# Right side and u of one chunk folded into two wide levels of the next, in a chunked RWKV-7 recurrence on TensorE

## The chip, the cores and the metric

One core of a Trainium2 chip runs the whole program. The metric is the device time of one execution in microseconds; the time of a kernel is the median of several runs.

## The reference

A decoder trunk of two layers (512 tokens, 1024 channels, float32): token mixer, cross-attention into 256 memory tokens, and a mixture of 32 SwiGLU experts. The mixer of the first layer is RWKV-7, and its recurrence is what the change touches. Per head (16 heads of 64 channels) a 64x64 state S is carried over the tokens:

```
def step(S, inp):
    r_t, d_t, k_t, v_t, kk_t, akk_t = inp
    s_kk = jnp.einsum('bhvk,bhk->bhv', S, kk_t)
    S = S * d_t[:, :, None, :] - s_kk[..., None] * akk_t[:, :, None, :] + v_t[..., None] * k_t[:, :, None, :]
    return S, jnp.einsum('bhvk,bhk->bhv', S, r_t)
```

The second layer's mixer is block-sparse attention. The rest of the program is not changed.

## The kernel before

The kernel is written engine by engine: each engine has a queue of its own in program order, and semaphores connect them. There is no planner; the order is written out by hand.

The recurrence works in chunks of 64 tokens, so there are 8 chunks (CH). The 16 heads are two groups g of 8 heads; a head pair lies on the two halves of the 128 partitions, so a group has 4 pairs (GP, index q) and two halves (h). All matmuls of the recurrence are 64x64: a "diagonal" tile reads the partitions of one half and writes the same half, an "off-diagonal" one writes the other half. A group has four PSUM banks (ps[4g] to ps[4g+3]).

For a chunk c, the steps are: `prepare` (VectorE) scales keys and values by decay and growth, which ScalarE makes in `exponentials`; `ahead_b` and `ahead_k` (TensorE) make the Gram matrices and turned copies; `masked_b` and `masked_k` (VectorE) mask them, which gives X, T, Bn, N and K. Then (1 - X) is inverted by squaring: Y is X transposed, and in `square` with i = 0 to 3 TensorE makes Y squared on off-diagonal tiles (64 columns, line 2242) and X squared beside Y's product with T on diagonal tiles (64 columns for i = 0, 128 otherwise, line 2243). ScalarE evicts Y in `power_out`, by `crossed` (two instructions of 64 partitions, line 946, each to the other half of the partitions); VectorE evicts X (line 1538) and adds to T (line 1540) in `level`. `last_square` and `times` with 4 and 5 end T. With T the chunk is solved: `right_side` makes N v + a S (line 2176), ScalarE evicts it whole (line 967), `solved` makes u = T times it (line 971 evicts it), and `out_and_state` makes the output and the state's update (lines 2291 and 2294), which VectorE adds to S in `state_on`.

Two chunks are in flight. In iteration c, TensorE's queue has for both groups, one after the other: square 0 of c; right side of c-1; square 1 of c; u of c-1; square 2 of c; output and state of c-1; square 3 of c with ahead_b of c+1; last square and T's product 4 of c; ahead_k of c+1; T's product 5 of c. ScalarE and VectorE follow with evictions in the order of `chunk_steps`, which also numbers the steps for the waits (`wait_pe`, `wait_act`, `wait_dve`). TensorE waits in `square` for Y (ScalarE) and for X and T (VectorE). In iteration 6 ScalarE also makes the squares and root of the memory's norm (`mem_std`, lines 920 and 923). SyncE loads the memory and mx_wkv (lines 624 and 626) once the last `kappa` of both groups is made. After the recurrence TensorE, SyncE and VectorE wait for the last counts of both groups.

Of the kernel before, what the change touches and what calls it, by code (L numbers as in the profile page):

```python
# [129 lines left out]
def chunk_steps(g):  # L130
# [5 lines left out]
    act += of(0, "decay", "growth", "bt", "kt", "y0")  # L136
    dve += of(0, *prep, "x0", "t0", "bn", "n", "k")
    for c in range(CH + 1):
        behind, ahead = (lambda *steps: of(c - 1, *steps)), (lambda *steps: of(c + 1, *steps))
        pe += of(c, "xy1") + behind("rhs") + of(c, "xy2") + behind("u") + of(c, "xy3") + behind("s", "o")  # L140
        pe += of(c, "xy4") + ahead("gram_b", "turned") + of(c, "y5", "t5") + ahead("y0", "gram_k") + of(c, "t6")
        act += of(c, "y1") + (ahead("decay", "growth") + behind("rhs") if g == 0 else behind("rhs") + ahead("decay", "growth"))
        act += of(c, "y2") + behind("u") + of(c, "y3")
        act += behind("o") + of(c, "y4") + ahead("bt") + of(c, "y5") + ahead("kt", "y0")
# [6 lines left out]
def trunk(nc, x_in, mem, positions, ln_mix, ln_mem, ln_memkv, ln_ffn, rw_mu, rw_w0, rw_w1, rw_w2, rw_a0, rw_a1,  # L151
# [3 lines left out]
    with ctx:  # L155
# [640 lines left out]
        def _(act):  # L796
# [164 lines left out]
            def power_out(g, c, i):  # L961
                wait_pe(act, g, c, f"xy{i}")
# [16 lines left out]
            for g in range(2):  # L979
                beta_out(g, 0)  # L980
                kappa_out(g, 0)
            for g in range(2):
                y0_out(g, 0)
            for c in range(CH + 1):
                if c < CH:
                    for g in range(2):
                        power_out(g, c, 1)
                for g in range(2):
                    if c + 1 < CH:
                        exponentials(g, c + 1)  # L990
                    if c:
                        if g == 0:
                            right_side_out(0, c - 1)
                            right_side_out(1, c - 1)
                if c < CH:
                    for g in range(2):
                        power_out(g, c, 2)
                if c:
                    for g in range(2):
                        solved_out(g, c - 1)  # L1000
                if c < CH:
                    for g in range(2):
                        power_out(g, c, 3)
# [3 lines left out]
                if c < CH:  # L1007
                    for g in range(2):
                        power_out(g, c, 4)
                    if c + 1 < CH:  # L1010
                        for g in range(2):
                            beta_out(g, c + 1)
                    for g in range(2):
                        wait_pe(act, g, c, "y5")
                        A(y_of(g, c, 5), half_bank(g, 1), ACT.Copy).then_inc(act_done[g], 1)
                    if c + 1 < CH:
                        for g in range(2):
                            kappa_out(g, c + 1)
                        for g in range(2):
                            y0_out(g, c + 1)  # L1020
# [161 lines left out]
        def _(dve):  # L1182
# [372 lines left out]
            for c in range(CH + 1):  # L1555
                if c < CH:
                    for g in range(2):
                        level(g, c, 0)
                    for i in range(1, 3):
                        if c + 1 < CH:  # L1560
                            prepare(i - 1, c + 1)
# [5 lines left out]
                if c < CH:  # L1567
                    for g in range(2):
                        level(g, c, 3)
# [3 lines left out]
                    for g in range(2):  # L1573
                        level(g, c, 4)
# [3 lines left out]
                    for g in range(2):  # L1578
                        level(g, c, 5)
# [395 lines left out]
        def _(pe):  # L1975
# [194 lines left out]
            def each_head(dst, width, *terms):  # L2170

                for q in range(GP):
# [510 lines left out]
```

## Time and profile before

| | |
|---|---|
| median of 3 runs | 2271.04 us (2268.97 to 2273.46) |
| the profiled execution | 2267.94 us, span 2266.1 us |
| mean granted clock of TensorE | 0.956 of full speed |
| recurrence: first to last of the squares of line 2242 | 235.9 to 416.8 us |
| busy share over the span | TensorE 85%, VectorE 38%, ScalarE 20%, GpSimd 9% |

The profile is of one execution on the core. Times in rows are microseconds from the span's start, and ns where noted. PE is TensorE's matmuls, PEld its weight loads, DVE VectorE, ACT ScalarE, POOL GpSimd, SP SyncE. L2242 is line 2242 of the kernel. "<-" behind an instruction names what it reads from, and in a wait the engine that it waited for; "issue" is time in which the engine waited for nothing that the profile shows.

### The profile page before, as it was taken

What the parts mean: (1) busy time and instruction counts of PE and PEld (TensorE: products, weight loads), DVE (VectorE), ACT (ScalarE), POOL (GpSimd) and SP (SyncE); (2) the same over time, 40 slices, a digit from 0 to 9 for tenths busy, and PEclk for the clock granted to TensorE, in tenths of its full rate; (3) what the DMA queues carried; (4) which work ended last, traced back from release to release, by engine and by line L of the source; (5) the groups of instructions that cost most, each with busy time, mean ns of one, the idle gap of its engine ahead of it and who ended that gap; (6) DMA issues with size and microseconds to landing.
All of it is one profiled execution on the core that took longest, in us unless ns stands there. A gap on an engine that the chain in (4) does not pass through costs nothing.

```text
span 2266.1 us, 32620 instructions
## 1 busy us (share of the span) xinstructions
PE 1936.4 (85%) x13644; PEld 1041.9 (46%) x13644; DVE 853.0 (38%) x1608; ACT 453.8 (20%) x1103; POOL 193.1 (9%) x234
## 2 busy tenths in 40 slices
PE   6999787899997887777876999999997888887773
PEld 5843777756744232232323445556845222322221
DVE  6755766674463110001003565751465111000003
ACT  2043666411211010000002005611112000000001
POOL 1000221010001111111110000000000111111110
PEclk9999999999998999999998999999998999999897
DMA  4210002213248999999994222024246999999995
GB/s 150 95 55 0 13 5 97 77 40 109 78 189 316 403 404 403 404 402 410 403 406 150 74 74 75 20 74 149 78 186 239 393 406 402 407 406 405 399 408 213
DMA packets 115936, 510.86 MB, mean 225 GB/s; under 512 B 21552, under 2 KB 22712, under 8 KB 99424
## 3 DMA queue, kind: packets, MB, share of 16 engines
q1 hardware_dynamic: 104688, 492.15, 56.0%
q0 software_dynamic: 10880, 16.81, 2.3%
q8 instruction: 96, 1.57, 0.3%
q14 instruction: 32, 0.26, 0.0%
q10 hardware_dynamic: 240, 0.07, 0.0%
HBM read 503.73 MB, written 24.12 MB: 233 GB/s over the span
## 4 chain that ended last, share of the span: by engine, by line
PE 62%; DMA 21%; DVE 8%; SPq 4%; issue 3%; ACT 3%; ACTq 0%; POOLq 0%; DVEq 0%
DMA big<-in_moe_w 20%; PE ps L2595 12%; PE ps L2051 12%; PE ps L2047 9%; PE ps L2624 4%; SPq L525 4%; PE ps L2030 2%; PE ps L2243 2%; PE ps L2128 2%; PE ps L2396 1%; PE ps L2494 1%; PE ps L2506 1%; PE ps L2357 1%; PE ps L2017 1%; PE ps L2402 1%
## 5 line engine op out<-in xcount | busy, mean ns | idle before, releaser
L2595 PE MATMUL ps<-big 128*64 128x512 f32 x2048 | 469.6, 612 | 61.3 <-DMA big<-in_moe_w 59.7
L2595 PEld LDWEIGHTS ps<-big 128*64 128x64 f32 x2048 | 160.3, 141 | 321.1 <-issue 306.5
L2624 PE MATMUL ps<-big 128*64 128x512 f32 x1024 | 266.5, 668 | 31.9 <-ACT big L1166 31.9
L2051 PE MATMUL ps<-big 128*128 128x512 f32 x672 | 289.9, 593 | 0.6 <-DVE big L1247 0.6
L1905 DVE SCALAR_TENSOR_TENSOR big<-big,ps 128x256 f32<-128x256 f32 x64 | 27.0, 421 | 511.5 <-ACT big L1159 511.5
L2047 PE MATMUL ps<-big 128*128 128x256 f32 x896 | 196.9, 383 | 6.3 <-DVE big L1389 6.3
L2051 PEld LDWEIGHTS ps<-big 128*128 128x128 f32 x672 | 127.5, 190 | 159.7 <-issue 158.3
L2047 PEld LDWEIGHTS ps<-big 128*128 128x128 f32 x896 | 172.4, 193 | 30.1 <-issue 6.5
L1896 DVE TENSOR_TENSOR big<-ps,gain_ffn 128x512 f32<-128x512 f32 x66 | 45.6, 691 | 367.3 <-PE ps L2630 367.3
L2624 PEld LDWEIGHTS ps<-big 128*64 128x64 f32 x1024 | 79.3, 150 | 177.8 <-issue 146.2
L1159 ACT ACTIVATE big<-ps 128x256 f32<-128x256 f32 x64 | 24.5, 383 | 555.0 <-PE ps L2595 555.0
L761 POOL DMA_INDIRECT scratch<-h_rows,big x34 | 33.0, 971 | 1168.6 <-DVE big L1881 775.9
L946 ACT ACTIVATE big<-ps 64x256 f32<-64x256 f32 x256 | 96.8, 378 | 63.5 <-PE ps L2243 35.8
L2606 PE MATMUL ps<-ident,big 128*128 128x128 f32 x128 | 28.0, 301 | 87.6 <-DVE big L1908 87.6
L1170 ACT ACTIVATE big<-ps 128x512 f32<-128x512 f32 x64 | 38.2, 597 | 285.6 <-PE ps L2624 270.4
L1274 DVE TENSOR_TENSOR big<-ps,big 128x512 f32<-128x512 f32 x112 | 70.6, 683 | 37.9 <-PE ps L2051 37.9
L2606 PEld LDWEIGHTS ps<-ident,big 128*128 128x128 f32 x128 | 12.8, 140 | 142.4 <-DVE big L1908 142.4
L768 POOL DMA_INDIRECT y_rows<-big x64 | 63.9, 998 | 76.8 <-ACT big L1170 59.2
L761 POOL DMA_INDIRECT big<-h_rows,big x34 | 32.7, 962 | 392.2 <-ACT big L1170 356.9
L2243 PE MATMUL ps<-big 64*64 64x128 f32 (+1 forms) x1024 | 62.8, 261 | 2.1 <-issue 2.1
L2128 PE MATMUL ps<-big 128*128 128x512 f32 x128 | 57.7, 608 | 4.6 <-DVE big L1408 4.6
L1308 DVE TENSOR_TENSOR big<-ps,big 128x512 f32<-128x512 f32 x64 | 41.9, 686 | 51.8 <-PE ps L2047 51.8
(351 smaller groups left out, 2423.7 us busy)
## 6 DMA issues: line engine op xcount, KB each, us to landing
big<-in_moe_w SPq DMA_DIRECT2D x182, 2048.0 KB, 33.6
big<-in_rw_wrkv SPq DMA_DIRECT2D x12, 1024.0 KB, 5.0
big<-in_mx_wkv SPq DMA_DIRECT2D x12, 1024.0 KB, 5.0
big<-in_moe_w SPq DMA_DIRECT2D x12, 1024.0 KB, 27.4
big<-in_mb_wqkv SPq DMA_DIRECT2D x12, 1024.0 KB, 6.5
big<-in_mx_wq SPq DMA_DIRECT2D x8, 1024.0 KB, 6.3
big<-in_mx_wo SPq DMA_DIRECT2D x8, 1024.0 KB, 5.0
big<-in_moe_w SPq DMA_DIRECT2D x16, 512.0 KB, 6.9
```

The source lines that it names most:

```text
L525: sp.dma_start(w13[b][:, s], src.rearrange("o p k n -> (o p) k n")).then_inc(e_w[l][3 * b + s], 16)
L761: pool.indirect_dma_start(hg[b], None, h_rows[l], bass.IndirectOffsetOnAxis(ap=idx_rows[0:BR, n_block:n_block + 1], axis=0), bounds_check= ...
L768: pool.indirect_dma_start(y_rows[l], bass.IndirectOffsetOnAxis(ap=idx_y[:, n_block:n_block + 1], axis=0), y[b], None, bounds_check=4 * T - ...
L946: ins = A(dst[to], src[at], ACT.Copy, scale=scale)
L1274: ins = V.tensor_tensor(x[:, t, cols], bank(s + (m, i))[:], x[:, t, cols], ALU.add)
L1896: V.tensor_tensor(hgT[b], ps[b][:].rearrange("p (k j) -> p k j", k=KT), gain, ALU.mult).then_inc(rowsT_out[l], 1)
L2047: ins = mm(d[:, j * 256:(j + 1) * 256], lhsT=quarter(w)[:, k, at], rhs=acts[:, k], start=k == 0, stop=k == 3)
L2051: ins = mm(d[:], lhsT=acts[:, k, i * P:(i + 1) * P], rhs=quarter(w)[:, k], start=k == 0, stop=k == 3)
L2128: ins = mm(d[:], lhsT=tiles(RE, KT)[:, k, t * P:(t + 1) * P], rhs=w[:, k, :], start=k == 0, stop=k == KT - 1)
L2243: ins = mm(ps[4 * g + 2][r, q * P:q * P + wide.stop * L], lhsT=Y[r, q], rhs=XT[r, q, wide].rearrange("p s t -> p (s t)"), start=True, stop ...
L2595: ins = mm(ps[2 + b][half * BR:(half + 1) * BR, :], lhsT=hgT[b][:, k], rhs=w13[set_][:, :, k, half * 256:(half + 1) * 256], start=k == 0, ...
L2624: ins = mm(ps[5 + b][half * BR:(half + 1) * BR, :], lhsT=hT[b][:, c0:c0 + BR], rhs=w2[set_][:, f, half * HB:(half + 1) * HB], start=f == 0 ...
```

## The change

The right side and u of chunk c-1 are no longer units of their own. `level_and_right_side` interleaves the right side, matmul by matmul, with the squares of i = 1, and `level_and_solved` interleaves u with those of i = 3. Both are written on off-diagonal tiles (`across`), so ScalarE evicts them by `crossed`. Y's last squaring also goes to off-diagonal tiles and is interleaved with T's product 4 in the new `last_square`; `power_out` evicts it crossed. The order of units changes: output and state of c-1 now stand behind i = 3; ahead_b of c+1 stands behind the last square, and ahead_k behind T's product 5. ScalarE's and VectorE's orders follow; `kappa_out` now stands behind `y0_out` of each group.

```
-        pe += of(c, "xy1") + behind("rhs") + of(c, "xy2") + behind("u") + of(c, "xy3") + behind("s", "o")
-        pe += of(c, "xy4") + ahead("gram_b", "turned") + of(c, "y5", "t5") + ahead("y0", "gram_k") + of(c, "t6")
+        pe += of(c, "xy1") + behind("rhs") + of(c, "xy2", "xy3") + behind("u") + of(c, "xy4") + behind("s", "o")
+        pe += of(c, "y5", "t5") + ahead("gram_b", "turned") + of(c, "t6") + ahead("y0", "gram_k")
...
+        act += of(c, "y1") + ahead("decay", "growth") + of(c, "y2")
+        act += behind("rhs") + of(c, "y3") if g == 0 else of(c, "y3") + behind("rhs")
+        act += behind("u") + of(c, "y4") + behind("o") + of(c, "y5") + ahead("bt", "y0", "kt")
...
-        dve += of(c, "x3", "t3") + behind("s_add", "s") + of(c, "x4", "t4")
-        dve += ahead("x0", "t0", "bn") + of(c, "t5") + ahead("n", "k") + of(c, "t6")
+        dve += of(c, "x3", "t3", "x4", "t4") + behind("s_add", "s") + of(c, "t5")
+        dve += ahead("x0", "t0", "bn") + of(c, "t6") + ahead("n", "k")
...
             def right_side_out(g, c):
                 wait_pe(act, g, c, "rhs")
-                A(groups[g]["rhs"], half_bank(g, 3), ACT.Copy).then_inc(act_done[g], 1)
+                crossed(groups[g]["rhs"], half_bank(g, 3)).then_inc(act_done[g], 1)
 
             def solved_out(g, c):
                 wait_pe(act, g, c, "u")
-                A(groups[g]["u"], half_bank(g, 3), ACT.Copy).then_inc(act_done[g], 1)
+                crossed(groups[g]["u"], half_bank(g, 3)).then_inc(act_done[g], 1)
...
+                if c < CH:
+                    power_out(0, c, 2)
+                if c:
+                    right_side_out(0, c - 1)
+                if c < CH:
+                    power_out(1, c, 2)
+                    power_out(0, c, 3)
+                    power_out(1, c, 3)
+                if c:
+                    right_side_out(1, c - 1)
                 for g in range(2):
                     if c:
...
+                        solved_out(g, c - 1)
+                    if c < CH:
+                        power_out(g, c, 4)
                 if c:
                     for g in range(2):
                         out_out(g, c - 1)
                 if c < CH:
                     for g in range(2):
...
+                        power_out(g, c, 5)
+                if c + 1 < CH:
                     for g in range(2):
...
+                        beta_out(g, c + 1)
+                    for g in range(2):
+                        y0_out(g, c + 1)
+                        kappa_out(g, c + 1)
...
+            def square(g, c, i, q, h):
+
+                r, other = halves[h]
+                XT, Y = groups[g]["XT"][c % 2], y_of(g, c, i)
+                mm(ps[4 * g + 1][other, q * L:(q + 1) * L], lhsT=XT[r, q, 0], rhs=Y[r, q], start=True, stop=True)
+                n = 2 if i else 1
+                return mm(ps[4 * g + 2][r, q * P:q * P + n * L], lhsT=Y[r, q],
+                          rhs=XT[r, q, 0:n].rearrange("p s t -> p (s t)"), start=True, stop=True)
+
+            def across(g, q, h, *terms):
+
+                r, other = halves[h]
+                for i, (lhs, rhs) in enumerate(terms):
+                    ins = mm(ps[4 * g + 3][other, q * L:(q + 1) * L], lhsT=lhs[r, q], rhs=rhs[r, q], start=i == 0,
+                             stop=i == len(terms) - 1)
+                return ins
...
+            def right_side_terms(g, c):
+
+                b = groups[g]
+                return (b["N"][c % 2], chunk_of(v_all, g, c)), (b["ar"][c % 3][:, :, 0], b["S"])
+
+            def level_and_right_side(g, c):
+
+                if c < CH:
+                    ready_level(g, c, 1)
+                if c:
+                    if c > 1:
+                        wait_act(pe, g, c - 2, "o")
+                        wait_dve(pe, g, c - 2, "s")
+                    wait_dve(pe, g, c - 1, "k")
+                for q in range(GP):
+                    for h in range(2):
+                        if c:
+                            a = across(g, q, h, *right_side_terms(g, c - 1))
+                        if c < CH:
+                            ins = square(g, c, 1, q, h)
...
+            def level_and_solved(g, c):
+
+                b = groups[g]
+                if c < CH:
+                    ready_level(g, c, 3)
+                if c:
+                    wait_act(pe, g, c - 1, "rhs")
+                    wait_dve(pe, g, c - 1, "t6")
+                for q in range(GP):
+                    for h in range(2):
+                        if c:
+                            a = across(g, q, h, (b["Tm"][(c - 1) % 2], b["rhs"]))
+                        if c < CH:
+                            ins = square(g, c, 3, q, h)
...
+            def last_square(g, c):
+
+                X, Y, Tm = groups[g]["X"][c % 2], y_of(g, c, 4), groups[g]["Tm"][c % 2]
+                wait_act(pe, g, c, "y4")
+                wait_dve(pe, g, c, "t4")
                 for q in range(GP):
                     for r, other in halves:
...
+                        y = mm(ps[4 * g + 1][other, q * L:(q + 1) * L], lhsT=X[r, q], rhs=Y[r, q], start=True, stop=True)
+                        t = mm(ps[4 * g + 2][r, q * P + L:(q + 1) * P], lhsT=Y[r, q], rhs=Tm[r, q], start=True, stop=True)
...
             for c in range(CH + 1):
                 if c < CH:
                     for g in range(2):
...
+                        level(g, c, 0)
+                for g in range(2):
+                    level_and_right_side(g, c)
                 if c < CH:
                     for g in range(2):
...
+                        level(g, c, 2)
+                for g in range(2):
+                    level_and_solved(g, c)
                 if c:
                     for g in range(2):
                         out_and_state(g, c - 1)
                 if c < CH:
                     for g in range(2):
...
+                        last_square(g, c)
+                    if c + 1 < CH:
+                        for g in range(2):
                             ahead_b(g, c + 1)
                     for g in range(2):
...
+                        last_times(g, c)
                     if c + 1 < CH:
                         for g in range(2):
                             ahead_k(g, c + 1)
```

## Rows read from the trace of the kernel before

**Rows 1.** The page: head, and engine busy time (share of the span) with instructions.

```profile
span 2266.1 us, 32620 instructions
...
PE 1936.4 (85%) x13644; PEld 1041.9 (46%) x13644; DVE 853.0 (38%) x1608; ACT 453.8 (20%) x1103; POOL 193.1 (9%) x234
```

**Rows 2.** One line's instructions: count, ns min/median/max, first and last start.

```profile
L2242 PE MATMUL ps<-big x1024: 212/219/268, 235.9 to 416.8; 64*64 64x64 f32 x171
```

**Rows 3.** By stretches: PE, PEld, DVE, ACT, POOL busy us, clock, DMA share, GB/s.

```profile
245.00:376.00 131.00, 111.21 (x4314) 105.05 (x4309) 87.39 (x236) 87.13 (x238) 28.10 (x23) 1.00 0.02 5
281.00:304.00 23.00, 19.72 (x785) 18.73 (x780) 15.46 (x45) 15.81 (x45) 5.07 (x4) 1.00 0.02 4
373.00:396.00 23.00, 14.25 (x585) 13.59 (x585) 11.59 (x33) 11.08 (x31) 5.16 (x4) 1.00 0.66 232
```

**Rows 4.** The chain of waits, 245 to 376 us: start us, us, what.

```profile
256.56 1.69 PE ps L2176 x58
...
266.04 0.99 issue
269.84 0.97 issue
...
285.66 0.46 PE ps L2243 x8
...
310.81 0.85 issue
314.54 0.63 issue
...
372.05 1.39 PE ps L2176 x46
```

**Rows 5.** Who waited for whom, 245 to 376 us: total us, times, longest.

```profile
PE ps L2242 <- issue: 3.1, 4, 1.2
...
PE ps L2261 <- issue: 1.9, 4, 0.7
PE ps L2242 <- DVE big L1540: 1.7, 5, 0.4
```

**Rows 6.** DMA queues, 245 to 376 us: packets, MB, share of 16 engines.

```profile
q8 instruction: 35, 0.57, 1.9%
```

**Rows 7.** ScalarE in order of time: start us, us, instruction, count.

```profile
296.61 0.66 ACT L1015 ACTIVATE big<-ps 128x256 f32<-128x256 f32 x2
297.30 3.14 ACT L946 ACTIVATE big<-ps 64x256 f32<-64x256 f32 x8
...
302.92 0.42 ACT L939 ACTIVATE big<-big 128x256 f32<-128x256 f32 x1
```

**Rows 8.** VectorE in order of time.

```profile
300.03 0.75 DVE L1540 TENSOR_TENSOR big<-ps,big 128x256 f32<-128x256 f32 x2
...
303.37 0.42 DVE L1506 TENSOR_TENSOR big<-big 128x252 f32<-128x252 f32 x1 [1.14 <-ACT big L939]
303.71 0.17 DVE L1507 COPY big<-big 128x4 f32<-128x4 f32 x1
303.78 0.42 DVE L1508 TENSOR_TENSOR big<-big 128x256 f32<-128x256 f32 x1
```

**Rows 9.** The chain of waits, 376 to 425 us.

```profile
384.63 3.52 issue
...
391.09 3.19 issue
...
395.70 0.38 ACT big L1015
...
399.27 2.19 ACT big L920 x4
401.48 1.28 ACT L923
...
404.58 0.39 ACT big L967
```

More of the change, by code:

```diff
@@ L135, in chunk_steps @@
     pe += of(0, "gram_b", "turned", "y0", "gram_k")
-    act += of(0, "decay", "growth", "bt", "kt", "y0")
+    act += of(0, "decay", "growth", "bt", "y0", "kt")
     dve += of(0, *prep, "x0", "t0", "bn", "n", "k")
@@ L980, in _ @@
                 beta_out(g, 0)
-                kappa_out(g, 0)
             for g in range(2):
                 y0_out(g, 0)
+                kappa_out(g, 0)
             for c in range(CH + 1):
@@ L1558, in _ @@
                         level(g, c, 0)
-                    for i in range(1, 3):
-                        if c + 1 < CH:
-                            prepare(i - 1, c + 1)
+                    if c + 1 < CH:
+                        prepare(0, c + 1)
+                    for g in range(2):
+                        level(g, c, 1)
+                    if c + 1 < CH:
+                        prepare(1, c + 1)
+                    for i in range(2, 4):
                         for g in range(2):
@@ L1568, in _ @@
                     for g in range(2):
-                        level(g, c, 3)
+                        level(g, c, 4)
                     if c + 1 < CH:
@@ L1573, in _ @@
                     for g in range(2):
-                        level(g, c, 4)
+                        level(g, c, 5)
                     if c + 1 < CH:
@@ L1577, in _ @@
                             masked_k(g, c + 1)
-                    for g in range(2):
-                        level(g, c, 5)
                 if c == CH - 2:
@@ L2226, in ahead_k, with ready_level @@
                 gram.then_inc(pe_done[g], 1)
-            def square(g, c, i):
-                b = groups[g]
-                XT, Y = b["XT"][c % 2], y_of(g, c, i)
+            def ready_level(g, c, i):
                 if i == 0:
@@ new lines, in across, with level @@
+            def across(g, q, h, *terms):
[4 more added lines that the diff above has]
+                return ins
+            def level(g, c, i):
+                ready_level(g, c, i)
+                for q in range(GP):
+                    for h in range(2):
+                        ins = square(g, c, i, q, h)
+                ins.then_inc(pe_done[g], 1)
@@ new lines, in level_and_solved @@
+            def level_and_solved(g, c):
[5 more added lines that the diff above has]
+                    wait_dve(pe, g, c - 1, "t6")
+                for q in range(GP):
+                    for h in range(2):
+                        if c:
+                            a = across(g, q, h, (b["Tm"][(c - 1) % 2], b["rhs"]))
+                        if c < CH:
+                            ins = square(g, c, 3, q, h)
+                if c:
+                    a.then_inc(pe_done[g], 1)
+                if c < CH:
+                    ins.then_inc(pe_done[g], 1)
@@ L2259, in times, with last_times @@
+                        t = mm(ps[4 * g + 2][r, q * P + L:(q + 1) * P], lhsT=Y[r, q], rhs=Tm[r, q], start=True, stop=True)
+                y.then_inc(pe_done[g], 1)
+                t.then_inc(pe_done[g], 1)
+            def last_times(g, c):
+                Y, Tm = y_of(g, c, 5), groups[g]["Tm"][c % 2]
+                wait_act(pe, g, c, "y5")
+                wait_dve(pe, g, c, "t5")
                 for q in range(GP):
@@ L2322, in _ @@
                     for g in range(2):
-                        square(g, c, 3)
-                        if c + 1 < CH:
+                        last_square(g, c)
+                    if c + 1 < CH:
+                        for g in range(2):
                             ahead_b(g, c + 1)
                     for g in range(2):
-                        last_square(g, c)
-                        times(g, c, 4)
+                        last_times(g, c)
                     if c + 1 < CH:
@@ L2331, in _ @@
                             ahead_k(g, c + 1)
-                    for g in range(2):
-                        times(g, c, 5)
             def mem_turned(l):
```

80 lines of the change are left out of this document (5 added, 75 removed).

## The prediction

> **What bounds the kernel now.** The page comes first [rows 1]: TensorE is busy 85% of 2266.1 us, so whatever shortens TensorE looks welcome. But the change touches the recurrence alone; its squares run from 235.9 to 416.8 us [rows 2]. The view by stretches [rows 3] shows 19.72 us of TensorE in a stretch of 23, at a granted clock of 1.00, with VectorE and ScalarE near 15.5: no engine is full. What are the missing 3 us? The chain of waits [rows 4] answers. It alternates between TensorE's matmuls and "issue", time in which TensorE waited for nothing that the profile shows. Over 245 to 376 us, TensorE's idle time put down to "issue" is 17.2 us (seven groups, the largest 3.1 and the smallest 1.9), that put down to other engines' results 2.3 us (three groups, the largest 1.7) [rows 5].
>
> The "issue" stalls are regular. In [rows 4] they end at 267.03 and 270.81, and at 311.66 and 315.17: 3.8 and 3.5 us apart, also where the code is in the middle of a unit. The DMA view has something of this rhythm [rows 6]: the queue of kind "instruction" brought 35 packets, 0.57 MB, in 131 us, so 16.3 KB every 3.74 us. In the same stretch TensorE has 4314 matmul and 4309 weight-load records, VectorE 236 and ScalarE 238 [rows 3]: 8623 over 35 packets are 246 to a packet, with TensorE's separate waits about 256 less a few missing. So the packets feed TensorE's unrolled code, and TensorE stalls at the seams. I read it as a loop: the next packet is asked for when the one before begins to run, and takes some 3.7 us, however fast the work is.
>
> That gives a floor. Every matmul of the code leaves two matmul and two weight-load records (line 2242 is 512 matmuls in the code, 1024 records in [rows 2]). A chunk has 384: 128 in the four levels, 16 for Y's last squaring, 32 for T's two products, 32 for the right side, 16 for u, 80 for output and state, 48 and 32 for the chunk ahead. That is 1536 instructions; with the 22 waits that ride on no weight load 1558, or 6.09 packets, 22.8 us. The right side starts at 256.56 us in one chunk and at 372.05 five chunks later [rows 4]: 23.1 us each. The floor is the period.
>
> A rule of the Trainium skill speaks against this reading. Its page "Runtime: NRT & Kernel Launch", section "Instruction fetch mechanics", has code come in 16 KiB blocks of 256 instructions, the next fetched while the current one runs, and the crossing mostly hidden because issue is slower than the fill. The trace agrees with the block, and not with the cost: 17.2 us of idle at the seams. By that rule the sum would be that of TensorE's work, the first rival below.
>
> **The change part by part.** *TensorE's work.* In [rows 4], 58 records of the right side (64 columns, two diagonal tiles) take 1.69 us, 58 ns for one on its tile; 8 records of 128 columns on two tiles take 0.46 us, 115 ns. For both groups the right side (32 records on each diagonal tile) is 1.87 us and a wide level (16 of 115 ns) 1.84. Together, each off-diagonal tile has 24 records of 64 columns per group, 1.40 us, above the diagonal's 0.92: 2.80 us for both, 0.91 saved. u (0.93 us) inside the other level: 16 records on an off-diagonal tile, 0.93 us per group, 0.91 saved. Y's last squaring beside T's product: 0.93 saved. That is 2.75 us in seven chunks and 0.93 in the first, 20 us. I cost it at nothing: there are 384 matmuls before and after, so 6.09 packets, and the floor covers the work. Without that cover the 20 us are real.
>
> *Waits.* The level that takes in the right side has five waits, the one with u four, the merged last square two, where the six units before had 2, 2, 2, 2, 2 and 1; the first of a unit rides on its weight load. That makes three separate waits more per group and chunk, 6 of 256 instructions: 0.09 us a chunk, 0.7 us in all.
>
> *ScalarE.* Right side, u and y5 now come from the other half of the partitions: two instructions of 64 partitions each, in place of one of 128. Eight halves take 3.14 us, 0.785 a pair; of two whole ones in 0.66 us the second starts about 0.28 after the first [rows 7]. Six evictions a chunk cost 0.5 us more, 3.0 us. ScalarE's busy time goes from 15.8 [rows 3] to about 18.8 us in 22.8: covered on average, not in every stretch.
>
> *The order.* Take the stretch from the end of ahead_k of group 0 (its y0 is in the bank) to the level i=2. Before, TensorE has there ahead_k of group 1, T's last products, and for both groups the first level, right side, level and u: 64+64+128+128+128+64 = 576 instructions, 2.25 packets, 8.4 us of cover. Behind y0, ScalarE needs y0, y0, y1, y1 (8 halves, 3.14 us) and decay (0.42 [rows 7]), then VectorE the five steps of prepare (0.34+0.07 by the starts in [rows 8], three more of 0.34: 1.43 us) and X and T of that level (0.75 for such a pair [rows 8]): 5.74 us, 2.7 to spare. After, T's last products have gone ahead of the stretch, TensorE has 64+128+256 = 448 instructions, 1.75 packets, 6.55 us. On ScalarE kappa_out now stands between the two y0 and behind the second: 12 halves, 4.71 us, then the same 0.42+1.43+0.75: 7.31 us. It is 0.8 us short. The level waits, all behind it in TensorE's queue waits, and if a seam follows the request for the next packet is late by as much. Elsewhere the floor still covers: from output to T's last products TensorE has 320+128+192+64 = 704 instructions, 10.3 us, against eight pairs on ScalarE (u, y4, out, y5), 6.3 us.
>
> The hand-over from chunk 6 to 7 is different: from 395.70 to 404.58 us ScalarE is the path already, since the squares and the root for the memory's norm (L920, L923) stand in its queue [rows 9]; two crossed y5 add 1.0 us. The two long stalls before it, 3.52 and 3.19 us [rows 9], fall where loads of mx_wkv pass at 232 GB/s [rows 3]; they are issued behind the last kappa, before and after. They hit two packets; one or three would be -2.7 or +2.7 us.
>
> Sum: 6 x 0.8 + 1.0 + 0.7 = 6.5 us. The profiled execution took 2267.94 us (span 2266.1), 3.1 below the median of the three runs: 2274.4 on its scale, 2277.5 on the median's, slower by 0.29%. Bounds: the 0.8 may be nothing where a packet has time to give (then +0.7 in all), or come at two more hand-overs, from level i=1 to 2 for group 1 and from 2 to 3, which lost the fillers between them: 7 x 2 x 0.8 = 11 us more. The end of the recurrence shifts all that follows one for one: the memory's transposes wait for both groups' last counts.
>
> **The rivals.** *TensorE's work counts.* If a packet's time shrank with the work, 20 us would come off: 2251 us. For it: 85% busy. Against it: idle at the seams, where the code has no wait. It decides once a packet lands before the one ahead of it has run. The rule of the skill's page above would have it so.
>
> *The floor takes all.* The 0.8 us are absorbed: +0.7, with the loads -2 to +3.4: 2271.7 us, no change. For it: a packet of 3.74 us has 111.21/35 = 3.18 us of busy TensorE now [rows 3], and 0.45 less after (2.75/6.09), so 1 us to give.
>
> *The hand-overs become the bound.* ScalarE's queue keeps its order, and the right side of group 0 now stands ahead of y2 of group 1. If each level waits for it, 6.5+11 us: 2288 us. For it: between the first two levels only the other group's 0.47 us covers a pair of 0.785. Against it: the same 1 us per packet.
>
> **How the numbers follow.** Forecast (3 to 12 us more) 0.45; floor takes all 0.25; TensorE's work counts 0.14; hand-overs bind 0.16. A measurement of this kernel tells about 0.2%, 4.5 us, from no change. Of the forecast's 0.45, 0.09 lies under that; of the floor's 0.25, 0.03 lies beyond it on either side. Slower 0.36+0.16+0.03 = 0.55; same 0.09+0.19 = 0.28; faster 0.14+0.03 = 0.17. The time is the forecast's, 2277.5. The range reaches down past the floor's case and its loads to 2264, so that most of the first rival is left out, and up to the third, 2288. The forecast's own range is 2274 to 2283.
>
> **What would show it.** Right: the instruction queue still at some 3.7 us a packet and 6.1 packets a chunk; TensorE's busy time in the recurrence 15 to 20 us less and its idle time up by more; waits of TensorE for L946 or L1540 ahead of the levels, above all i=2; ScalarE busy 18 to 19 of 23 us. Wrong: packets less than 3.4 us apart or chunks under 22 us (then the packet is no floor); or chunks as long as before without such waits (then the 0.8 us are absorbed); or loads that stall TensorE at another number of packets.

## The result, and the profile after

Seven runs of the changed kernel have a median of 2280.27 us (2277.58 to 2284.77), seven of the kernel before 2269.72 us (2265.75 to 2273.46). The ratio is 1.0050, 95% interval 1.0038 to 1.0061: the change costs about 11 us. The forecast was 6.5 us more, 2277.5.

The page of the profiled execution (2279.14 us), and a row of the squares, whose lines 2242 and 2243 are now 2231 and 2233:

```profile
span 2277.3 us, 32668 instructions
...
PE 1920.3 (84%) x13644; PEld 1032.3 (45%) x13644; DVE 850.1 (37%) x1608; ACT 473.9 (21%) x1151; POOL 192.5 (8%) x234
...
L2233 PE MATMUL ps<-big x1024: 213/269/473, 236.7 to 424.9; 64*64 64x128 f32 x128, 64*64 64x64 f32 x43
```

Against [rows 1], TensorE's records are the same 13644, its busy time is 16 us less, ScalarE has 48 instructions and 20 us more, and the span is 11.2 us longer. So work was taken off TensorE, and the time rose all the same. The stretches, in the columns of [rows 3], and the queue of the code, as in [rows 6]:

```profile
245.00:376.00 131.00, 100.18 (x4144) 91.66 (x4144) 82.14 (x230) 95.50 (x256) 29.27 (x24) 0.99 0.02 4
...
281.00:304.00 23.00, 16.95 (x737) 15.75 (x736) 13.96 (x40) 16.77 (x46) 4.93 (x4) 1.00 0.02 4
```

```profile
q8 instruction: 32, 0.52, 1.7%
```

8288 records of TensorE (matmuls and weight loads) came in 32 packets: 259 to a packet, where 246 were found before (one packet more or less at the ends of the stretch is 8 records in this number). A packet came every 4.09 us, where it was 3.74. Who waited for whom, 245 to 376 us (total us, times, longest):

```profile
PE ps L2203 <- issue: 4.7, 3, 1.7
PE ps L2240 <- ACT big L946: 4.4, 5, 0.9
PE ps L2329 <- issue: 3.9, 5, 1.6
PE ps L2240 <- issue: 3.0, 4, 0.9
...
PE ps L2231 <- ACT big L946: 1.8, 4, 0.9
...
PE ps L2231 <- DVE big L1537: 1.3, 3, 0.8
...
PE ps L2240 <- DVE big L1537: 0.8, 1, 0.8
```

L2240 is `across` (right side and u), and L946 is `crossed`. Eleven groups put down to "issue" sum to 22.0 us and five put down to results to 8.5; before, the sums were 17.2 and 2.3 [rows 5]. Both rose.

The traces also record each packet, and with that "issue" can be divided. In the kernel before, all 23 "issue" stalls of this stretch end 2.3 to 2.9 us after a packet of the queue of the code has started: they are seams between packets. In the changed kernel 21 of 25 do so (2.2 to 2.9 us), 19.0 us in all. The other four, 3.0 us, are those ahead of L2240 in the rows above. They end 3.2 to 3.8 us after a packet has started, and at each of them a semaphore wait of TensorE's sequencer ends (1.70, 1.70, 1.36 and 1.01 us), on VectorE's count of group 0.

Where in a chunk does TensorE wait? These are ScalarE in order of time and the chain of waits over the same stretch:

```profile
302.18 0.77 ACT L946 ACTIVATE big<-ps 64x256 f32<-64x256 f32 x2 [1.68 <-PE ps L2203]
303.87 4.72 ACT L946 ACTIVATE big<-ps 64x256 f32<-64x256 f32 x12 [0.92 <-PE ps L2180]
308.62 0.42 ACT L939 ACTIVATE big<-big 128x256 f32<-128x256 f32 x1
```

```profile
252.36 0.92 PE ps L2315 x24
...
303.89 0.36 ACT big L946
304.26 0.38 ACT big L946
...
307.83 0.38 ACT big L946
308.22 0.38 ACT big L946
308.62 0.42 ACT big L939
...
310.90 0.34 DVE big L1537
...
373.88 0.69 PE ps L2315 x23
```

From 303.87 to 308.6 ScalarE evicts twelve halves without a pause (y0, kappa and y0, kappa of the two groups, then y1 and y1), and for those 4.7 us, decay, prepare and T of the level behind, the chain lies on ScalarE and VectorE. Over the whole stretch `crossed` has 13.3% of the chain; before, it had 1.7%. T's last product (L2315) goes from 252.36 to 373.88 in five chunks, 24.3 us each, against 23.1 [rows 4]: 1.2 us a chunk. By another mark, the first product of the output (L2329, 268.1 to 388.2; L2291 before, 263.6 to 378.9), it is 24.0 against 23.1, so the price is 1.0 to 1.2 us a chunk.

In the first of these five chunks the granted clock is at 0.50 for 3.4 us, with TensorE busy throughout; before, it was 1.00 in the whole stretch:

```profile
258.30:261.70 3.40, 3.40 (x81) 3.40 (x83) 1.70 (x6) 2.27 (x7) 0.00 (x0) 0.50 0.00 0
```

That is at most 1.7 us of the five chunks' 6.0. By the output's mark this chunk takes 24.4 us and the four others 23.6 to 24.5, so the clock doesn't carry the loss.

Next comes the end of the recurrence, on the chain from 376 us on (L2373 is the first of the matmuls that turn the memory; in the kernel before that is L2342, at 429.22 us):

```profile
388.62 3.63 issue
...
396.58 1.87 issue
...
409.54 2.19 ACT big L920 x4
411.74 1.28 ACT L923
...
441.36 2.46 PE ps L2373 x16
```

The two long stalls beside the loads have not grown (3.52 and 3.19 in [rows 9]). The squares and root of the memory's norm start at 409.54 instead of 399.27, and the turning of the memory 12.1 us later than before. Of these 12.1 us the five middle chunks are 6.0. ScalarE's first decay is 0.8 us late (228.24, before 227.46). From the norm's squares to the turning 31.8 us pass, before 30.0: 1.9 more. The 3.5 that are left lie in the first two chunks and in the one with the loads. Behind the recurrence the changed kernel wins 0.9 us back: 11.2 in the span.

What happens at the norm is seen in two stretches of 4 us from the start of its squares (L920), first of the changed kernel, then of the kernel before (columns of [rows 3]):

```profile
409.54:413.54 4.00, 0.00 (x0) 0.00 (x0) 0.41 (x3) 3.95 (x7) 0.00 (x0) 0.80 0.00 0
413.54:417.54 4.00, 2.22 (x52) 2.25 (x54) 2.01 (x4) 1.23 (x4) 0.00 (x0) 0.50 0.02 4
```

```profile
399.27:403.27 4.00, 2.51 (x110) 2.37 (x112) 0.71 (x4) 3.94 (x7) 0.00 (x0) 1.00 0.02 4
403.27:407.27 4.00, 2.90 (x103) 2.79 (x101) 2.90 (x7) 2.79 (x9) 0.00 (x0) 1.00 0.01 4
```

While ScalarE makes the norm (seven instructions, 3.9 of 4 us), TensorE before was busy for 2.51 us: the first level and the right side stood next in its queue, and what they need had been made. Now it has not one matmul in these 4 us. The right side is tied to the level i=1, which needs y1 (ScalarE) and X (VectorE) of the first level. y1 stands behind the norm in ScalarE's queue. X stands behind the scaling of the memory in VectorE's queue (L1496), and that needs the norm. Of group 0, y1 is out at 414.04 us and X at 415.2, so X comes last:

```profile
413.47 1.42 DVE L1496 TENSOR_SCALAR big<-big,mrstd 128x1024 f32<-128x1024 f32 x2
414.80 0.75 DVE L1535 COPY big<-ps 128x256 f32<-128x256 f32 x2
```

```profile
PE ps L2240 <- issue: 5.9, 1, 5.9
```

The last row is TensorE's wait, from 404 to 420 us. It is booked as "issue", but its sequencer has a semaphore wait of 6.20 us on VectorE's count of group 0 that ends at 415.26 us. The granted clock falls, and TensorE takes up its work at 0.50 (1.2 GHz).

### The profile page after: what moved, and what is told of

It reads as the page before. It is cut to its first block, busy times and chain, and to the rows that moved or that the text cites. A ratio compares the mean times of both kernels' runs of the same rounds, so it can differ in the third digit from the quotient of the medians.

```text
span 2277.3 us, 32668 instructions
## 1 busy us (share of the span) xinstructions
PE 1920.3 (84%) x13644; PEld 1032.3 (45%) x13644; DVE 850.1 (37%) x1608; ACT 473.9 (21%) x1151; POOL 192.5 (8%) x234
## 4 chain that ended last, share of the span: by engine, by line
PE 62%; DMA 21%; DVE 7%; SPq 4%; ACT 3%; issue 3%; ACTq 0%; POOLq 0%; DVEq 0%
DMA big<-in_moe_w 20%; PE ps L2050 13%; PE ps L2626 12%; PE ps L2046 9%; PE ps L2655 4%; SPq L525 4%; PE ps L2029 2%; PE ps L2127 2%; ACT big L946 1%; PE ps L2427 1%; PE ps L2525 1%; PE ps L2388 1%; PE ps L2537 1%; PE ps L2233 1%; PE ps L2016 1%
## 5 line engine op out<-in xcount | busy, mean ns | idle before, releaser
L2626 PE MATMUL ps<-big 128*64 128x512 f32 x2048 | 473.8, 617 | 73.8 <-DMA big<-in_moe_w 70.7
L2626 PEld LDWEIGHTS ps<-big 128*64 128x64 f32 x2048 | 160.7, 142 | 337.5 <-issue 323.1
L2050 PE MATMUL ps<-big 128*128 128x512 f32 x672 | 289.7, 593 | 0.0
L2655 PE MATMUL ps<-big 128*64 128x512 f32 x1024 | 244.7, 621 | 31.9 <-ACT big L1163 31.9
L2655 PEld LDWEIGHTS ps<-big 128*64 128x64 f32 x1024 | 74.2, 141 | 161.2 <-issue 127.0
L946 ACT ACTIVATE big<-ps 64x256 f32<-64x256 f32 x352 | 133.0, 378 | 65.4 <-PE ps L2329 20.0
L1156 ACT ACTIVATE big<-ps 128x256 f32<-128x256 f32 x64 | 24.5, 383 | 573.7 <-PE ps L2626 573.7
L1271 DVE TENSOR_TENSOR big<-ps,big 128x512 f32<-128x512 f32 x112 | 70.7, 684 | 38.2 <-PE ps L2050 38.2
L2233 PE MATMUL ps<-big 64*64 64x128 f32 (+1 forms) x1024 | 72.8, 274 | 1.3 <-issue 1.3
L2231 PE MATMUL ps<-big 64*64 64x64 f32 x1024 | 65.7, 227 | 7.7 <-ACT big L946 3.9
L2231 PEld LDWEIGHTS ps<-big 64*64 64x64 f32 x1024 | 59.4, 137 | 13.4 <-ACT big L946 9.4
```

Source lines behind the costliest of these rows:

```text
L946: ins = A(dst[to], src[at], ACT.Copy, scale=scale)
L1271: ins = V.tensor_tensor(x[:, t, cols], bank(s + (m, i))[:], x[:, t, cols], ALU.add)
L2050: ins = mm(d[:], lhsT=acts[:, k, i * P:(i + 1) * P], rhs=quarter(w)[:, k], start=k == 0, stop=k == 3)
L2231: mm(ps[4 * g + 1][other, q * L:(q + 1) * L], lhsT=XT[r, q, 0], rhs=Y[r, q], start=True, stop=True)
L2233: return mm(ps[4 * g + 2][r, q * P:q * P + n * L], lhsT=Y[r, q], rhs=XT[r, q, 0:n].rearrange("p s t -> p (s t)"), start=True, stop=True)
L2626: ins = mm(ps[2 + b][half * BR:(half + 1) * BR, :], lhsT=hgT[b][:, k], rhs=w13[set_][:, :, k, half * 256:(half + 1) * 256], start=k == 0, ...
```

## The experiments

Each run was measured beside runs of the kernel before on the same chip, and ratios are to those; a ratio need not be the quotient of the two medians. Theory one is the prediction's: packets of code set the period, so saved work buys nothing, and what is lost is lost where evictions come late. Its rival is that TensorE's work counts. A second question came with the traces: is it ScalarE's load (more, smaller evictions) that costs, or the order in its queue and VectorE's?

**Less code, same order.** The kernel before, and the changed one, without kappa's turned copy and without the product of k and v in the state's update; both leave this part of the reference out. 128 matmul instructions a chunk go, half a packet.

```
-    m = beta if q < 2 else b["kappa"]
-    for p in range(2 * (q % 2), 2 * (q % 2) + 2):
...
+    t = mm(ps[4 * g + 3][other, cols], lhsT=beta[r, q], rhs=ident[r, r], start=True, stop=True)
...
-    if i < 2:
-        lhs_s, rhs_s = ((kt, v), (bt, of(b["u"])))[i]
+    if i == 1:
```

> The kernel before, leaving out kappa's turned copy on TensorE and its product with v in the state (so the state lacks the term k v). That is 32 of 384 matmuls of a chunk, 128 instructions, half a packet; the tile that is longest in either unit (off-diagonal in output and state, diagonal in ahead_b) keeps all its records, so TensorE's time per unit stays. Theory A (a packet of instructions per 3.74 us is the floor): 0.5 x 3.74 = 1.87 us less a chunk, 8 chunks, 13 to 15 us less, about 2255 us. Theory C (TensorE's work): 0 to 1 us less.

> The changed kernel, leaving out kappa's turned copy on TensorE and its product with v in the state (the state lacks the term k v): 128 instructions of a chunk, half a packet, less; longest tiles unchanged. The same cut took 9 to 10 us from the kernel before. Theory A' (seams and hand-overs add up: a packet is 2.4 us plus its transfer, and each wait for ScalarE that holds up a seam is added to it): 6 to 12 us less than the 2280 of the changed kernel. Theory D (the changed kernel is bound by ScalarE's hand-overs, and the packets are hidden under them): 0 to 3 us less.

The kernel before came to 2258.51 us, ratio 0.9954 (0.9937 to 0.9972), 9 us less by the medians and 10 by the ratio; the changed kernel to 2269.27, 1.0005 (0.9993 to 1.0017), 10 us less than the change by the ratios. The stretch and the queue of the code in the first of the two:

```profile
245.00:376.00 131.00, 116.00 (x4235) 110.44 (x4238) 96.00 (x254) 92.40 (x252) 33.77 (x28) 1.00 0.04 13
```

```profile
q8 instruction: 33, 0.54, 1.6%
```

The packets come a little less often than before (33 in 131 us, where it was 35), and a chunk takes 21.8 us by the output's mark, where it was 23.1. So instructions count: 9 to 10 us are 70 to 80% of what half a packet in seven chunks would give (0.5 x 3.74 x 7 = 13 us). The changed kernel gains as much from the cut as the kernel before, so its loss is not one of code.

**More work, same code.** In the kernel before, T's two products are written 128 columns wide (the added half is not used): the same instructions, some 1.8 us of TensorE's work a chunk more.

```
-    ins = mm(ps[4 * g + 2][r, q * P + L:(q + 1) * P], lhsT=Y[r, q], rhs=Tm[r, q], ...)
+    ins = mm(ps[4 * g + 2][r, q * P:(q + 1) * P], lhsT=Y[r, q],
+             rhs=XT[r, q].rearrange("p s t -> p (s t)"), ...)
```

> The kernel before with the two products of T 128 columns wide in place of 64 (the other 64 are X, written to a half of the bank that nobody reads any more); the same number of instructions, the output unchanged. Theory A (packet floor): the work is covered by the 0.5 us of idle time of each packet, 0 to 3 us more. Theory C (TensorE's work): 2 products x 2 groups x 8 records on a tile x 57 ns = 1.8 us a chunk, 14.7 us more, about 2284 us.

2271.95 us, ratio 1.0020 (1.0009 to 1.0032): 4.4 us where all of the work would have been 14.7.

```profile
245.00:376.00 131.00, 116.64 (x4237) 111.87 (x4239) 86.27 (x233) 85.20 (x232) 29.50 (x24) 1.00 0.02 4
```

TensorE is busy 5.4 us longer than in [rows 3], and its "issue" idle time falls from 17.2 to 13.3. Over the whole run two thirds of the added work disappear, in the five middle chunks of this trace about half (24.0 us a chunk by the output's mark, where it was 23.1). This is a soft floor, not a hard one.

**ScalarE's load alone.** The kernel before with right side, u and y5 evicted in two instructions of 64 partitions (in place, not crossed), so the load of the change without its order.

```
-    A(groups[g]["rhs"], half_bank(g, 3), ACT.Copy).then_inc(act_done[g], 1)
+    by_halves(groups[g]["rhs"], half_bank(g, 3)).then_inc(act_done[g], 1)
```

> The kernel before, with right side, u and y5 evicted by two ScalarE instructions of 64 partitions each in place of one of 128 (not crossed, same places): 3.0 us more ScalarE work a chunk, as in the change, and nothing else of it. Theory A (order): there is 2.7 us to spare in the stretch from y0 to level 2 and 0.5 us come into it per right side, so 0 to 3 us more. Theory B (load): the change's whole loss of about 10 us, 2280.

2270.12 us, ratio 1.0010 (1.0001 to 1.0020): 2.3 us of the 11, with 0.2 to 4.5 in the interval.

**kappa_out first.** The changed kernel with `kappa_out` behind `beta_out`, ahead of both y0, where it stood before.

```
-        act += ... + of(c, "y5") + ahead("bt", "y0", "kt")
+        act += ... + of(c, "y5") + ahead("bt", "kt", "y0")
...
                         beta_out(g, c + 1)
+                        kappa_out(g, c + 1)
```

> The changed kernel with one thing moved: ScalarE evicts kappa's turned copy right behind beta's, ahead of both y0. Theory A (order): with 1.6 us of ScalarE's two kappa evictions out of the chain from y0 to the first two levels, TensorE's waits for ScalarE ahead of levels 0 and 1 (1.2 us in the chunk that starts near 302 us) go, and the chunk falls from 24.3 us to about the packet floor of 23.1: 7 to 9 us less, 2271 to 2273 us. Theory B (load): what costs is that ScalarE has 3 us more to do in each chunk; its work is the same here, so the time stays at 2280.

2273.16 us, ratio 1.0026 (1.0015 to 1.0037). One place in ScalarE's queue is about half of the loss. In its trace the results that TensorE waits for fall from 8.5 to 4.1 us; "issue" stays high, at 23.2.

**The same with whole evictions.** On top of it, right side, u and y5 are evicted whole; the two heads of a pair are then exchanged in these three, so the output is another one.

> The kernel with kappa's eviction early, and right side, u and y5 evicted whole, one instruction of 128 partitions as before the change (they are not crossed, so the two heads of a pair are exchanged in these three, and the output is another one). ScalarE has 3.0 us a chunk less to do. Kappa early stands at a ratio of 1.0026 to the kernel before, 6 us. Theory B' (the rest is ScalarE's load): 5 to 7 us less, level with the kernel before. Theory E (the rest is the order of the units, levels without fillers between them): 0 to 2 us less.

2276.9 us, ratio 1.0029 (1.0015 to 1.0043). A lighter ScalarE (85.5 us busy of 131, with kappa_out first 100.2) brings no gain. With the halves in the kernel before, which cost 2.3 us, this rules out the load as the main cause.

**Wide turns.** beta and kappa turned by 128x128 transposes (112 instructions a chunk less), evicted in four parts, in the kernel before and in the one with kappa_out first.

```
-    t = mm(ps[4 * g + 3][other, cols], lhsT=m[r, p], rhs=ident[r, r], start=True, stop=True)
+    t = nc.tensor.transpose(ps[4 * g + 3][:, (i * GP + p) * L:(i * GP + p + 2) * L],
+                            m[:, p:p + 2].rearrange("p q t -> p (q t)"), ident[:])
```

> The kernel before, with beta and kappa turned by transposes of 128x128 (two pairs of heads at once, one matmul record each) in place of 64x64 matmuls by the unit matrix (two records each); ScalarE spreads them by four instructions of 64x128 in place of two of 64x256. The output is unchanged. A chunk has 112 instructions less, 0.44 packets; TensorE's work grows by some 0.5 us a group where tiles no longer share the array. Theory A (the packets are the floor): 0.44 x 3.74 = 1.6 us a chunk, 13 us less, of which the kernel with less code realized two thirds, so 8 to 10 us less, under 2260. Theory B (ScalarE's load, 1.6 us a chunk more here): 3 to 5 us more.

> The same transposes in the kernel with kappa's eviction early, where ScalarE is fuller (18.8 us a chunk, 20.4 with the four-part evictions). Theory A: as much less as in the kernel before, 8 to 10 us from 1.0026, so about 0.998. Theory B: ScalarE is now the bound, 20.4 us and its waits for TensorE: no gain, or up to 5 us more.

2267.31 us, ratio 0.9988 (0.9979 to 0.9997), and 2278.94 us, 1.0042 (1.0029 to 1.0056). Nearly as much code went as with the first cut, but the kernel before gains 2.7 us by the ratio, and the one with kappa_out first (1.0026) gains nothing. The stretch in the first of these:

```profile
245.00:376.00 131.00, 117.87 (x4000) 109.36 (x3996) 88.36 (x241) 94.66 (x288) 29.99 (x24) 1.00 0.02 4
```

TensorE is busy 6.7 us longer than in [rows 3] with 314 matmul records fewer, "issue" is down to 8.5 us, and ScalarE carries 7.5 us more. Whether it is TensorE's work or ScalarE's four-part evictions that ate the rest, these two runs don't tell.

**What is in "issue".** With kappa_out first, VectorE in order of time:

```profile
307.35 0.41 DVE L1537 TENSOR_TENSOR big<-ps,big 128x256 f32<-128x256 f32 x1
307.68 0.41 DVE L1503 TENSOR_TENSOR big<-big 128x252 f32<-128x252 f32 x1
...
308.75 0.42 DVE L1510 TENSOR_TENSOR big<-big 128x256 f32<-128x256 f32 x1
309.09 0.42 DVE L1535 COPY big<-ps 128x256 f32<-128x256 f32 x1
309.42 0.41 DVE L1537 TENSOR_TENSOR big<-ps,big 128x256 f32<-128x256 f32 x1
```

and the chain of the same stretch:

```profile
308.68 0.34 PE ps L2233 x7
309.02 0.92 issue
```

The gap of 0.92 us is booked as "issue". But the trace's record of TensorE's sequencer has a semaphore wait of 1.70 us that ends there (308.18 to 309.88 us), on VectorE's count of group 0, as in the changed kernel: level 3 waits for X and T of level 2 (309.09 and 309.42), and these stand behind `prepare` of group 1 (307.68 to 309.1). In the kernel before, output and state stood between the levels 2 and 3 and covered it; no such wait ends at a stall of its stretch. So `prepare` of group 1 was moved behind level 3, with kappa_out first and without:

```
-                    for g in range(2):
-                        level(g, c, 1)
-                    if c + 1 < CH:
-                        prepare(1, c + 1)
-                    for i in range(2, 4):
+                    for i in range(1, 4):
                         for g in range(2):
                             level(g, c, i)
+                    if c + 1 < CH:
+                        prepare(1, c + 1)
```

> Kappa early as before, and VectorE's prepare of group 1 (1.4 us) moved from ahead of level 2 to behind level 3. Theory F (in kappa early the level i=3 with u waits for VectorE, held by a semaphore wait of 1.7 us that the chain of waits books as issue, because prepare stands ahead of X and T of level 2): the chunk falls from 23.6 us by 0.4 to 0.9, 3 to 6 us less than the ratio 1.0026 of kappa early, 0.9995 to 1.001. Theory G (what is left lies in the last chunks, where loads and the memory's norm meet the recurrence): no more than 1 us less.

> The changed kernel with only VectorE's prepare of group 1 moved behind level 3; kappa's eviction stays where the change put it. Theory F: the wait ahead of level 3 goes, those ahead of levels 0 and 1 stay: 2 to 4 us less than 1.0050. Theory A alone (all of the loss is kappa's place on ScalarE): no change.

2268.41 us, ratio 1.0013 (1.0001 to 1.0024), and 2274.6 us, 1.0033 (1.0020 to 1.0047). Each is below its counterpart, by 0.13% and 0.17%, some 3 to 4 us; the intervals overlap in both pairs, so one pair alone would not carry it. In the traces the sequencer's wait ahead of level 3 of group 0 is down to 0.3 to 0.7 us. But a new wait, 0.4 to 1.0 us, has come ahead of level 3 of group 1, whose right side stands behind both y3 in ScalarE's queue. In the second run the rows of `across` (now L2238), which had 3.0 us of "issue" and 4.4 us for L946 in nine waits, become one:

```profile
PE ps L2238 <- ACT big L946: 9.4, 11, 0.9
```

So a good part of this wait was moved and not removed.

**All of it late.** kappa_out first, `prepare` of both groups behind level 3, and the exponentials behind y4 instead of between y1 and y2:

```
-        act += of(c, "y1") + ahead("decay", "growth") + of(c, "y2")
+        act += of(c, "y1", "y2")
...
+        act += behind("u") + of(c, "y4") + ahead("decay", "growth") + behind("o") + of(c, "y5") + ...
...
+        dve += of(c, "x1", "x2", "t2", "x3", "t3", "x4", "t4")
+        dve += ahead(*prep) + behind("s_add", "s") + of(c, "t5")
```

> Kappa early, and both prepares behind level 3 on VectorE, with the exponentials that they need behind y4 on ScalarE (1.3 us out of the stretch between y1 and y2). Theory F: nothing but evictions stands between the levels then, so the packets are the floor, 22 to 23 us a chunk: level with the kernel before or up to 4 us faster, 0.998 to 1.000. Theory G: like kappa early, 1.002 to 1.003. The loads of mx_wkv wait for the last kappa and come some 8 us later in the last chunks; if they meet more packets there, 3 us more.

2265.24 us, ratio 0.9999 (0.9988 to 1.0009): in the time the whole loss is gone. Its stretch and three of its waits, the last from 395 to 404 us:

```profile
245.00:376.00 131.00, 105.67 (x4320) 95.42 (x4313) 91.73 (x243) 101.62 (x273) 30.79 (x24) 1.00 0.02 5
```

```profile
PE ps L2237 <- ACT big L946: 4.6, 7, 1.0
PE ps L2200 <- issue: 3.0, 3, 1.4
...
PE ps L2237 <- issue: 4.6, 1, 4.6
```

"issue" sums to 12.2 us and results to 11.5; before it was 17.2 and 2.3. TensorE is busy 5.5 us less than in [rows 3] for as many records (L2237 is `across`), and waits that much longer.

The loss was not given back place by place. The five middle chunks take 115.8 us by the output's mark (changed 120.2, before 115.3), so there the order has repaired it. At the norm nothing is repaired: TensorE still stands for 4.6 us ahead of the right side, and from the norm's squares to the turning of the memory 32.5 us pass (changed 31.8, before 30.0). In return, the way from the sixth output to the norm takes 15.4 us, where the changed kernel needs 21.3 with its units in the same order. The last kappa comes later here, and with it the loads (384.4 to 401.8 us, changed 379.9 to 401.9): they pass in part while TensorE stands at the norm anyway, and the "issue" stalls beside them ahead of the norm are 2.5 us instead of 6.0. No run takes the order between the levels and this shift of the loads apart.

**The late order without the change.** Is the late order a gain by itself, which would hide a loss? The same two moves in the kernel before, as far as its units allow: the exponentials behind y3, both `prepare` behind level 2.

```
-        act += of(c, "y2") + behind("u") + of(c, "y3")
+        act += of(c, "y2") + behind("u") + of(c, "y3") + ahead("decay", "growth")
...
+        dve += of(c, "x1", "x2", "t2", "x3", "t3") + ahead(*prep)
```

> The kernel before with both prepares behind level 2's X and T on VectorE (ahead of the state's update) and the exponentials behind y3 on ScalarE, so the late order that brought the changed kernel level with before, put into before alone. Theory A (the order only mattered because the change took away the units that covered it): no change, ratio 0.998 to 1.002, chunks of 23.1 to 23.2 us. Theory B (the late order is worth something by itself): 3 to 8 us less, ratio under 0.9985, and then the folded units still lose that much where both have the same order. Theory C (ahead_b, which stands two units earlier here, now waits for prepare): slower by 2 to 8 us, with waits of TensorE for L1508 or L1510 in the trace.

2266.81 us, ratio 0.9998 (0.9986 to 1.0010). The late order is no gain by itself, and here it is no gain either that the loads come late (382.7 to 402.0 us): from the sixth output to the norm 20.2 us pass, as without it (20.4). So the order pays only where the change has taken away the units that covered it, and with a good order on both sides the folded units are worth nothing that shows; by the two intervals, that is to within some 0.2%.

## Why the prediction came out as it did

**The cause was right, and its places were in part not.** Saved work of TensorE, costed at nothing, bought nothing that shows, and steps that stood in the wrong place of another engine's queue cost. The sum, 6.5 us, came out 4 us low with its shares elsewhere than told; that the time lies in the forecast's own range (2274 to 2283 us) is in part luck. The first rival (TensorE's work counts, 2251) is out: cuts of code pay about 10 us without a change of order, added work is paid at a third, and the repaired kernel only ties. At that third the work saved, 1.0 us in each of eight chunks, would be worth 2 to 3 us, as much as the crossing costs; the tie can't tell this from nothing. The second rival (the floor takes all, 2271.7) is out too: the interval begins at 1.0038. With the first rival falls, for this code, the rule of the Trainium skill's page "Runtime: NRT & Kernel Launch", section "Instruction fetch mechanics", that the crossing is mostly hidden. TensorE's idle time at "issue", a part of which is waits, is 12 to 27 us of 131 in the kernels above that do all of the work in 64x64 tiles, and in the kernel before all 17.2 us of it end 2.3 to 2.9 us after a packet has started.

**The floor is softer than told.** The prediction took 3.74 us a packet "however fast the work is". The packets came at 4.09 us here, added work cost a third, and a cut packet gave 70 to 80%. Of the signs that were to show the prediction right, the waits for L946 came, and the two packets at the loads. Three did not: 3.7 us a packet; 15 to 20 us less of busy TensorE in the recurrence (it is 4.2 us: 160.9 from 225 to 429.2 us before, 156.7 from 225 to 441.4 now, some of it at half clock); and 18 to 19 us of ScalarE in 23 (16.77). As to the work saved, 2.75 us a chunk was too much. By busy time, 111.21 of 131 us at 23.1 us a chunk are 19.6 us, and 100.18 at 24.3 are 18.6: 1.0 us a chunk. This error cost the forecast nothing, as the term was set at zero. Why so little of the work went is not shown.

**The stretch to level i=2.** The working gave 12 halves 4.71 us and the whole chain 7.31; the trace has 4.72, and 7.36 from 303.87 to 311.23, the end of T (310.82 and 0.41 us on VectorE). The price was 0.8 us a chunk, and 1.0 to 1.2 came. Two things were mis-sized. The wait does not gather at the level that was named: TensorE stands up to 0.9 us ahead of the level with the right side (L2240 for L946, 4.4 us in all, the largest group for a result), where y1 comes out behind the second kappa, and less ahead of i=2. And the second hand-over, from level 2 to 3, was named only as a bound; it binds, through `prepare` of group 1 in VectorE's queue, and moving that away gave some 3 to 4 us in all.

**ScalarE's crossing.** 3.0 us a chunk more was forecast, 15.8 to 18.8 of 23. By the whole stretch it is 87.13 to 95.50 of 131 us, per chunk 15.4 to 17.7: 2.3 more. Its cost by itself is 2.3 us over all chunks (the halves in the kernel before).

**The hand-over from chunk 6 to 7** is the term that failed most in size: 1.0 us for two crossed y5. What is late there is not y5 but the cover. The right side, which ran beside the memory's norm, is tied to y1 and X, which stand behind the norm and the scaling; TensorE is busy for 2.22 of 8 us there, before for 5.41. The prediction had the norm in ScalarE's queue, but not the scaling in VectorE's, which ends the wait. With the 1.9 us behind the norm and some 3.5 us of the first chunks and the loads, 6 of the 12 us lie outside the middle chunks (7 by the output's mark). How the 3.5 divide stays open: no run took the loads or the norm away, and the granted clock, which is at 0.50 from 391.4 to 401.6 us and was 1.00 there before, may have a share.

**Loads.** They hit two packets, as forecast, with stalls of 3.63 and 1.87 us.

**The third rival** (each level waits for ScalarE, 2288) was half right: the 11 us lie between the forecast and it, in the upper part of the forecast's own range, and each chunk does wait at the right side (0.89 us for L946).

## What to carry to other kernels

Before two units are merged, ask what the small one was good for when it stood alone: here it held TensorE busy while other engines' long steps ran, and merged it inherits the waits of both. Where an engine stalls at the seams of its code, work taken off it buys little (here nothing that shows), and instructions taken off buy more: count them first. And after a reorder, go through each other queue for steps that stood where they were covered (here kappa's eviction, `prepare`, the exponentials, the norm): moving the first three brought the time back to that of the kernel before, in part perhaps through the loads, and the stop at the norm, which no run moved, stayed.

## What the runs showed of the hardware

"issue" in the waits of TensorE was mostly code that is late, and not only that. In the kernel before, all 23 stalls of 131 us end 2.3 to 2.9 us after a packet of code has started. In the changed kernel, of a semaphore wait of 1.70 us of its sequencer 0.92 us were booked as "issue", and of one of 6.20 us at the norm 5.85.

The granted clock fell where TensorE stood, and not each time. In the changed kernel it fell behind a stretch with 0.62 us of matmuls in 4, beside the loads:

```profile
388.00:392.00 4.00, 0.62 (x34) 0.48 (x26) 0.79 (x3) 2.27 (x6) 2.12 (x2) 0.93 1.03 406
392.00:396.00 4.00, 3.75 (x121) 3.75 (x123) 0.85 (x2) 0.76 (x2) 0.00 (x0) 0.50 1.05 393
```

and again at the norm. The kernel before has such a stretch too (384 to 388 us, busy for 0.63), and its clock stays at 1.00 through the whole end of the recurrence. The kernel before in the late order has 0.54 and 0.61 from 392 to 400 us, and its span is 2266.0 us, as without (2266.1); as its order differs too, that doesn't show what the dip cost. What the dip at the norm cost was not tried by itself either.
